# Head norms of an RWKV-7 mixer as 16 rows by 512 columns, and its value tiles back in plain order

### Which function is being tuned?

```python
k = (x + xx * mu[2]) @ w_rkv[1]
v = (x + xx * mu[3]) @ w_rkv[2]
w_log = -jax.nn.softplus(-(w0 + jnp.tanh(xw @ w1) @ w2).astype(jnp.float32)) - 0.5
decay = jnp.exp(-jnp.exp(w_log))
a = jax.nn.sigmoid(a0 + (xa @ a1) @ a2)
kk = (k * k_k).reshape(B, S, H, N).astype(jnp.float32)
kk = kk / jnp.maximum(jnp.linalg.norm(kk, axis=-1, keepdims=True), 1e-12)
k = k * (1.0 + (a - 1.0) * k_a)
```

### Which lines change?

The head norms were held as 128 partitions (four blocks of 32, one for each 128 tokens) by 128 columns, and are held as 16 partitions by 512 columns. A sum is one matmul of 16 output rows by 512 columns in place of four of 32 by 128; a cast is one matmul against a 16x1024 matrix of zeros and ones, which VectorE builds, in place of eight of 64 by 128. The low-rank tiles go over eight PSUM banks in place of six, after the head sums have been read; the value tiles come whole, after all low-rank tiles, each followed by casts and a diagonal gram. VectorE inverts the norms after two decay tiles and not before. One exponential gets buffers of its own, so that a value tile's copy no longer waits for "hat". Set 1 of the solve is cut in slices of 4 steps and not of 6.

```diff
-        ROWS = VSGF[:, 0:P]
+        ROWS = VSGF[0:NHR, 0:S]
+        CAST = LE[:].rearrange("p a b c t -> p (a b c t)")[0:NHR, 0:D]
...
             def head_sums(bank, n, src):
                 o = NHR - 2 - 2 * n
-                for b in range(ST):
-                    ins = mm(ps[b * 32:b * 32 + 32, bank, 0:P], cst2("sel", o, 32), src[:, b * P:b * P + P], start=(n == 0), stop=(n == KT - 1))
-                return ins
+                return mm(ps[0:NHR, bank, :], cst2("sel", o, NHR), src, start=(n == 0), stop=(n == KT - 1))
             def head_cast(bank, n):
-                for b in range(ST):
-                    for e in range(2):
-                        own = b * 32 + 2 * n + e
-                        ins = mm(ps[e * HD:e * HD + HD, bank, b * P:b * P + P], cst("ident")[:, own:own + 1].to_broadcast([P, HD]), ROWS,
-                                 start=True, stop=True)
-                return ins
+                return mm(ps[:, bank, :], CAST[:, n * P:n * P + P], ROWS, start=True, stop=True)
...
-            lora_tiles(0, 3)
+            pe.wait_ge(kk["root"], 1)
+            for n in range(KT):
+                if n >= 4:
+                    pe.wait_ge(lw, n - 3)
+                    pe.wait_ge(la, 3 + n - 3)
+                mm(ps[:, n % 4, :], ring[0:HD, 2, n * P:n * P + P], TW, start=True, stop=True).then_inc(lora, 1)
+                ins = mm(ps[:, 4 + n % 4, :], ring[HD:P, 2, n * P:n * P + P], TA_, start=True, stop=True)
+                ins.then_inc(rw["lora_a"] if n < KT - 1 else used, 1)
             pe.wait_ge(mix, 5 * KT)
-            value_tile(0, 0, 3)
-            lora_tiles(3, 5)
-            value_tile(0, 3, 5)
-            lora_tiles(5, KT)
-            pe.wait_ge(rw["g2"], 1)
-            value_tile(0, 5, 6).then_inc(used, 1)
-            value_tile(0, 6)
             pe.wait_ge(lw, KT)
             pe.wait_ge(la, 3 + KT)
+            pe.wait_ge(rw["g2"], 1)
+            pe.sem_inc(used, 1)
             pe.wait_ge(kk["root"], 2)
...
             kk_cast(0)
             kk_cast(1)
-            value_tile(1)
-            kk_cast(2)
-            diagonal_grams(0)
-            kk_cast(3)
-            value_tile(2)
-            diagonal_grams(1)
...
-            value_tile(7)
-            diagonal_grams(7)
+            for n in range(KT):
+                rkv_tile(B_V, n, KT + n, MIX[0])
+                if n < 3:
+                    kk_cast(2 * n + 2)
+                    kk_cast(2 * n + 3)
+                diagonal_grams(n)
...
-            av(ROWS, ps[:, 7, 0:P], ACT.Sqrt).then_inc(kk["root"], 1)
+            av(ROWS, ps[0:NHR, 7, :], ACT.Sqrt).then_inc(kk["root"], 1)
...
-                av(VH[:, n, :], N[:, n, :], ACT.Exp, scale=K0)
+                if n >= 4:
+                    act.wait_ge(rw["hat"], n - 3)
+                av(Z[:, 24 + n % 4, :], N[:, n, :], ACT.Exp, scale=K0)
...
             def values(n):
                 act.wait_ge(used, B_V + n + 1)
-                act.wait_ge(rw["hat"], n + 1)
...
                 diagonal(n)
                 if n == 3:
+                    act.wait_ge(rw["hat"], KT)
                     solve_in(0)
...
+            def heads_channels():
+                own = cst("ident")[0:NHR, 0:NHR].unsqueeze(2).to_broadcast([NHR, NHR, HD])
+                v.tensor_copy(CAST.rearrange("p (h c) -> p h c", h=NHR), own)
...
+            decay(0)
+            decay(1)
             dve.wait_ge(kk["root"], 1)
             ts(ROWS, ROWS, 1e-12, None, ALU.max)
             dve.drain()
             v.reciprocal(ROWS, ROWS).then_inc(kk["root"], 1)
-            decay(0)
-            decay(1)
...
-                solve(1, 6 * n, min(6 * n + 6, SUB - 1))
+                solve(1, 4 * n, min(4 * n + 4, SUB - 1))
```

More of the change, by code:

```diff
@@ L151 @@
 _at = 0
-for _name, _n in (("mask1", 2 * CH), ("mask2", 2 * CH), ("upper", SUB), ("lower", SUB), ("reset", S), ("ones", P), ("sel", NHR + 30)):
+for _name, _n in (("mask1", 2 * CH), ("mask2", 2 * CH), ("upper", SUB), ("lower", SUB), ("reset", S), ("ones", P), ("sel", 2 * NHR - 2)):
     C2COL[_name] = (_at, _n)
@@ L1062, in _ @@
             pe.wait_ge(la, 3)
[L1064 to L1084, removed]
-            lora_tiles(0, 3)
-            pe.wait_ge(mix, 5 * KT)
-            value_tile(0, 0, 3)
-            lora_tiles(3, 5)
-            value_tile(0, 3, 5)
-            lora_tiles(5, KT)
-            pe.wait_ge(rw["g2"], 1)
-            value_tile(0, 5, 6).then_inc(used, 1)
-            value_tile(0, 6)
+            pe.wait_ge(kk["root"], 1)
[6 more added lines that the diff above has]
+                ins.then_inc(rw["lora_a"] if n < KT - 1 else used, 1)
+            pe.wait_ge(mix, 5 * KT)
             pe.wait_ge(lw, KT)
             pe.wait_ge(la, 3 + KT)
+            pe.wait_ge(rw["g2"], 1)
+            pe.sem_inc(used, 1)
             pe.wait_ge(kk["root"], 2)
@@ L1864, in _ @@
                 act.wait_ge(lora, 2 + n)
-                av(N[:, n, :], ps[:, 1 + n % 3, :], ACT.Sigmoid, bias=par2("w0", n, 1)).then_inc(lw, 1)
+                av(N[:, n, :], ps[:, n % 4, :], ACT.Sigmoid, bias=par2("w0", n, 1)).then_inc(lw, 1)
                 if n < KT - 1:
@@ L1869, in _ @@
                     act.wait_ge(used, B_LORA + 3)
-                av(Y[:, n, :], ps[:, 4 + n % 3, :], ACT.Sigmoid, bias=par2("a0", n, 1)).then_inc(la, 1)
+                av(Y[:, n, :], ps[:, 4 + n % 4, :], ACT.Sigmoid, bias=par2("a0", n, 1)).then_inc(la, 1)
             def exps(n):
@@ L2629, in _ @@
                     mixed(m, mu, n)
+            heads_channels()
             dve.wait_ge(cst2_in, 16)
@@ L2659, in _ @@
                 tt(b, b, a, ALU.mult)
-                tt(k, k, VH[:, n, :], ALU.mult)
+                tt(k, k, Z[:, 24 + n % 4, :], ALU.mult)
                 dve.drain()
@@ L2664, in _ @@
                 stt(a4[:, :, 0], a4[:, :, 0], -1.0, MID[:, 0, n, :], ALU.mult, ALU.mult)
-                tt(b, b, VH[:, n, :], ALU.mult).then_inc(rw["hat"], 1)
+                tt(b, b, Z[:, 24 + n % 4, :], ALU.mult).then_inc(rw["hat"], 1)
             def r_hat(n):
@@ L2998, in second_constants @@
         "ones": r // HD == c // HD,
-        "sel": np.arange(NHR + 30)[None] - (NHR - 2) == r // HD,
+        "sel": np.arange(2 * NHR - 2)[None] - (NHR - 2) == r // HD,
     }
```

### What did one profiled run look like?

How to read it: one execution, slowest core, us unless ns; L and a number is a source line. 1 busy time by engine, 2 the same in 40 slices (tenths; PEclk the granted TensorE clock), 3 DMA queues, 4 the chain that set the end, 5 groups by cost and what they waited for, 6 DMA issues and landing times.

```text
span 3646.7 us, 52307 instructions
## 1 busy us (share of the span) xinstructions
PE 3539.7 (97%) x19658; PEld 2749.3 (75%) x19658; DVE 1744.6 (48%) x2651; ACT 1353.4 (37%) x2300; POOL 1270.6 (35%) x602
## 2 busy tenths in 40 slices
PE   8999999999999999999999999999999998999998
PEld 7877687888788767788877677788854597767886
DVE  2656657443345664754335642604147665435042
ACT  3234523332323453333325544423225143444232
POOL 4422243444443223444443143344300012424442
PEclk9999999999999999999999999999999999999999
DMA  3421122222223111222222222222222301212222
GB/s 138 126 75 48 52 81 87 98 98 104 90 100 117 51 53 67 84 92 97 99 98 96 101 98 70 86 94 98 104 98 71 92 4 42 93 64 93 98 98 81
DMA packets 101269, 313.21 MB, mean 86 GB/s; under 512 B 26592, under 2 KB 26720, under 8 KB 100192
## 3 DMA queue, kind: packets, MB, share of 16 engines
q1 hardware_dynamic: 81792, 298.90, 23.6%
q10 hardware_dynamic: 19296, 11.76, 1.3%
HBM read 302.23 MB, written 5.24 MB: 84 GB/s over the span
## 4 chain that ended last, share of the span: by engine, by line
issue 44%; PE 36%; POOL 17%; DVE 1%; ACT 1%; DMA 1%; POOLq 0%; DVEq 0%; SPq 0%; ACTq 0%
POOL ring_r L2829 17%; PE ps L474 9%; PE ps L475 9%; PE ps L476 9%; PE ps L1157 2%; PE ps L1081 1%; PE ps L836 1%; PE ps L1010 1%; PE ps L1036 1%; DMA ring<-in_weights 0%; PE ps L1194 0%; PE ps L1183 0%; PE ps L1111 0%; PE ps L1266 0%; POOLq L2828 0%
## 5 line engine op out<-in xcount | busy, mean ns | idle before, releaser
L2829 POOL TENSOR_TENSOR ring_r<-ring,rounded_r 128x1024 fp32r<-128x1024 f32 x504 | 1237.2, 2458 | 1967.2 <-ACT rounded_r L1338 1966.8
L474 PE MATMUL ps<-source_hi,rounded_r 128*128 128x512 f32 x2560 | 1024.1, 400 | 41.6 <-issue 11.8
L1338 ACT ACTIVATE rounded_r<-ring 128x1024 fp32r<-128x1024 f32 x504 | 533.1, 1058 | 1303.5 <-PE ps L476 1180.6
L475 PE MATMUL ps<-source_hi,ring_r 128*128 128x512 f32 x2560 | 1001.6, 391 | 0.0
L474 PEld LDWEIGHTS ps<-source_hi,rounded_r 128*128 128x128 f32 x2560 | 483.8, 189 | 170.6 <-issue 30.8
L476 PE MATMUL ps<-X_lo,rounded_r 128*128 128x512 f32 x1536 | 602.3, 392 | 0.0
L475 PEld LDWEIGHTS ps<-source_hi,ring_r 128*128 128x128 f32 x2560 | 484.1, 189 | 96.3 <-issue 2.4
L476 PEld LDWEIGHTS ps<-X_lo,rounded_r 128*128 128x128 f32 x1536 | 290.2, 189 | 62.4
L476 PE MATMUL ps<-N_lo,rounded_r 128*128 128x512 f32 x768 | 299.2, 390 | 0.0
L2368 DVE SCALAR_TENSOR_TENSOR T<-ps,PAR,T 128x511 f32<-128x511 f32 (+1 forms) x176 | 131.5, 749 | 227.3 <-ACT T L1570 211.0
L474 PE MATMUL ps<-H_hi,rounded_r 128*128 128x512 f32 x512 | 199.2, 389 | 0.0
(11 more groups left out here) (489 smaller groups left out, 5275.0 us busy)
## 6 DMA issues: line engine op xcount, KB each, us to landing
ring<-in_weights SPq DMA_DIRECT2D x560, 512.0 KB, 3.2
X<-in_x SPq DMA_DIRECT2D x2, 1024.0 KB, 7.1
PAIR<-Z ACTq DMA_DIRECT2D x32, 64.0 KB
out_x<-X SPq DMA_DIRECT2D x4, 512.0 KB, 2.6
SWAP<-Z ACTq DMA_DIRECT2D x4, 256.0 KB, 6.0
MEM<-in_mem ACTq DMA_DIRECT2D x1, 1024.0 KB, 4.7
mem_keys<-Z ACTq DMA_DIRECT2D x1, 1024.0 KB, 3.9
diag_in<-Y ACTq DMA_DIRECT2D x8, 128.0 KB, 2.2
```

The source lines that it names most:

```text
L474: mm(o, lh, rh, start=start, stop=False)
L475: mm(o, ll, rh, start=False, stop=False)
L1338: av(RH[:, j, :], ring[:, j, :], ACT.Copy).then_inc(w_hi, 1)
L2829: nc.gpsimd.tensor_tensor(RL[:, j, :], ring[:, j, :], RH[:, j, :].bitcast(F32), ALU.subtract).then_inc(w_lo, 1)
```

### What were the times without the change?

| | |
|---|---|
| time, median of 3 | 3648.67 us (3646.3 to 3650.07) |
| the profiled execution's own time | 3648.67 us, span 3646.7 us |
| TensorE matmul busy | 3539.7 us (97% of the span) |
| VectorE / ScalarE / GpSimd busy | 1744.6 / 1353.4 / 1270.6 us |
| granted TensorE clock | 0.991 |

### Faster or slower?

The edit cost 0.61% of the run time.

The changed kernel takes 3674.51 us (median of 4 runs, 3667.11 to 3675.9); the kernel before took 3649.37 us in the same comparison. The ratio is 1.0061, 95% interval 1.0049 to 1.0074: slower by 22 us (18 to 27 us). On the 3648.67 us of before, that ratio gives 3670.9 us. The execution that was profiled took 3667.68 us, near the short end of the runs, with a span of 3665.6 us against 3646.7 us. Over all 23 executions of the changed kernel on record the median is 3671.41 us, so the median of the four lies high.

The account below looks back on a forecast made before the run. Bound: TensorE up to the last query tile, then set 1's last step, DRAM, ScalarE's 16 transfers and first copy. That copy 19.3 us late, less 1.5 us slack, leaves about 17.8 us: 3666.5 us, range 3657 to 3672 us.

Parts of the forecast that it names:

- The solve ends behind the last query tile and the chunks wait for it: Set 1's last step at 2907.2 us, behind the last r_hat; plus 14.05 us, first copy near 2921.3 us, 19.3 us late.
- The 1.5 us of slack: Before the first block product: TensorE used ScalarE's first copy some 1.5 us after it ended, leaving about 17.8 us of loss.
- TensorE is late by 7.5 us at the query tiles: From head sums to query tiles: longer sums, later first cast and unhidden value tile 0 start the query tiles 7.5 us later.
- a value tile that no longer hides: Value tile 0 no longer fills the time in which ScalarE drains the low-rank tiles: 7 us more.
- cheaper casts: Casts of the head norms on TensorE, ahead of the query tiles: claimed to give back about 1 us.
- the waits for VectorE's loop: TensorE's waits for VectorE ahead of the query tiles: claimed to change by little.
- Nothing behind gives them back: Behind the first copy of chunk 0: the about 17.8 us that remain are not recovered later.
- The strongest way to no loss: Interleaving hides little, value tiles run without stalls, chunks need set 1 only in their second unit: 3650 us; same, chance 0.05.

### Why was the prediction right in its direction and short in its size?

The main cause of the 22 us: about 11 us come from the slices of 4 in set 1 of the triangular solve, and 8.6 us from TensorE reaching the query tiles later, because of the head sums' layout and the plain order of the value tiles. Slices of 4 alone, put into the kernel before, cost 11 us (3660.48 us, ratio 1.0030); with slices of 6 put back the changed kernel took 3661.77 us, ratio 1.0039 in place of 1.0061 (8 us less by the ratios, 10 us less than the median of all 23 executions of the changed kernel). From the query tiles to the first block product it is 68.17 us with slices of 6 and 77.7 us with slices of 4, each with and without the rest of the change.

Point by point:

- **The solve ends behind the last query tile and the chunks wait for it: right.** The prediction put the last step of set 1 at 2907.2 us and ScalarE's first copy at 2921.3 us, which makes it about 2922.3 us for the first block product; the trace has 2907.00, 2920.32 and 2921.34 us. Seven slices of 4 leave three of the 31 steps for the eighth turn, which is behind the last query tile; then the way out to DRAM and ScalarE's 16 transfers follow, 13.3 us, and nothing is left to overlap with them. The prediction took 14.05 us for that way, as before, 0.7 us too long. The 1.5 us of slack that it took off hold: the block product came 2.50 us after the copy began before, and 1.02 us after it now.
- **TensorE is late by 7.5 us at the query tiles: right in size, 8.6 us counted from the head sums, 7.3 us by position, but its terms stood for something else.** The head sums took 7.04 us as foreseen, and the first cast came 1.8 us later, as foreseen. The prediction then added 7 us for a value tile that no longer hides, took off 1 us for cheaper casts, and let the waits for VectorE's loop change by little. The casts are no cheaper: two took 1.97 us before and 1.98 us after at full clock. What the runs show is that VectorE's loop sets the pace: with the casts in the first three turns it is 34.41 us from first to last cast, in the changed kernel and with the plain order alone, and 34.43 us where matmuls on constants kept the first casts at full clock. Five value tiles, on TensorE alone, come behind. From first cast to query tiles it is 77.3 us in place of 70.6 us, 6.8 us more where the prediction had about 5.7 us.
- **Layout and order overlap, by the traces.** Up to the query tiles the layout alone cost 5.3 us, the plain order alone 6.5 us, 1.4 us of it by a lower clock behind the last cast, and both together 8.6 us: with the plain order the sums count only by how far they put off the first cast, 3.5 us. The times are too coarse to confirm it: 8 us for the layout alone, 4 us for the order alone, 14 us (9 to 19 us) for both with slices of 6.
- **"Nothing behind gives them back" held, but more was lost behind: the term that the sum lacked.** 17.8 us were forecast, 22 us measured (18 to 27 us). The granted clock fell to 0.50 while TensorE waited for the transfers, and the first unit of the chunks behind took 10.27 us in place of 8.40 us, 1.9 us; with matmuls on constants in that wait the clock stayed at 1.00 and the unit took 8.40 us again. By positions the parts are 8.6 us up to the query tiles, 9.5 us from there to the first block product and 1.9 us of clock, 20.0 us, where the forecast had 7.5, 10.3 and nothing. The Trainium skill, page "TensorE: Matmul & The Clock Gate", section "What's actually happening", says that the throttled level is the default and that activity releases it; the trace agrees, with 0.53 from 2916 to 2920 us, in the wait, 0.50 in the next 4 us and 1.00 again from 2928 us. The first two casts, behind a wait of 3.56 us, took 3.75 us in place of the 1.98 us of the next two, but VectorE's loop hid that.
- **What stays open.** In the profiled execution the parts add up to 20.0 us, and that execution, at 3667.68 us, is one of the shortest of 23, whose median is 3671.41 us and whose range goes up to 3675.9 us. The rest, some 2 us of the ratio, is in no trace. The lower clock is a candidate: the two executions with a mean granted clock of 0.989 took 3667.68 and 3668.22 us, the eight with 0.987 from 3669.78 to 3675.9 us, though the thirteen between, with 0.988, cover nearly the whole range. Value tile 0 took 8.53 us in one execution and 10.08 us in another by the same code. Filling TensorE's two longest waits with matmuls on constants did not settle it: 3671.16 us, no difference from the changed kernel that can be measured; in its trace 1.9 us are gained in the first unit and 1.7 us lost up to the query tiles.
- **The strongest way to no loss that the prediction named, about 3650 us, did not come about.** It supposed among other things that the chunks, each worked in two units of eight heads, need set 1 only in their second unit. GpSimd does use it only there, but ScalarE issues the 16 transfers ahead of its first copy in its program order, and that copy started 0.04 us after the last issue had ended at 2920.28 us.

### What carries over to other kernels?

When work is sliced into the gaps of a loop, look at which turn ends it and at what waits behind: here 6 steps a turn end two turns early and hide 13 to 14 us of transfers, 4 a turn end three steps too late and hide nothing, while with the slices alone changed the busy time of every engine stays within 4 us. Count also in what order an engine issues: transfers that only the second unit needs hold up the first one if the same engine issues them ahead of its first copy. That is read from the program order and the trace; no run moved the copy ahead of the transfers. And where one engine's loop is fed by another's order, moving the feeds to the front does not make the loop faster; it leaves the rest of the work uncovered behind it.

### What did the runs show of the hardware?

- Head sums of the same data took 1.95 us as 64 records of 32 output columns by 128 and 7.04 us as 16 records of 16 by 512. The Trainium skill, page "TensorE: Matmul & The Clock Gate", section "Part 3: Packing small matmuls — row/col tiling", says that small matmuls on different tiles of the array run concurrently; the trace agrees, with a factor of 3.6 for the four groups of 32 columns.
- VectorE's reciprocal took 0.95 us for 128 partitions by 128 columns and 3.34 us for 16 by 512, the same number of head norms up to padding: four times the columns cost 3.5 times the time, and an eighth of the partitions gave nothing back. It was off the path here: it ended at 2765.50 us, ScalarE's last sigmoid, for which TensorE waited, at 2766.10 us.
- ScalarE's issuing of 16 transfers of 32 KB took 10.6 us, 0.66 us each, before (5.26 and 5.32 us for eight) and after (5.26 and 5.31 us), and its next copy started only behind it.
- The lower clock came behind short waits as well: in the changed kernel with matmuls on constants in TensorE's two long waits, the granted clock was 0.76 and 0.57 behind waits of 1.40 and 0.90 us, and the value tiles that followed took 8.46 and 8.83 us in place of 7.13 us. It does not always: in the kernel before with slices of 4 it stayed at 1.00 behind waits of 2.12 and 0.62 us.
